# Moving one sigmoid row and its scan from SBUF into PSUM, with five page buffers and three new engine orders

**Profile.** One profiled execution on the slowest core, in us unless ns is written; L12 is line 12 of the kernel. 1 busy time (PEld: TensorE's weight loads), 2 busy tenths in 40 slices (PEclk: granted clock), 3 DMA queues, 4 the chain that ended last, 5 costly groups with the idle time before them and its releaser, 6 DMA issues.

```text
span 966.2 us, 11765 instructions; the slowest of 8 cores (958.4 to 966.2 us)
## 1 busy us (share of the span) xinstructions
PE 915.0 (95%) x4074; PEld 675.8 (70%) x4074; DVE 652.8 (68%) x532; ACT 490.0 (51%) x519; POOL 135.8 (14%) x83
## 2 busy tenths in 40 slices
PE   3999999999999999999889899999999989899997
PEld 1788888888888888666666766776566655666774
DVE  5744433444334446867699568899988878688996
ACT  3422222222122223564655358777777667577775
POOL 5100000000000005234489010000000007000000
PEclk9999999999999999999999799999999998799999
DMA  8622322222322223633445979999999999699993
GB/s 251 208 88 92 110 104 88 88 88 102 117 87 88 88 92 127 215 113 117 132 122 148 180 243 322 339 338 329 335 338 338 336 336 300 93 322 339 339 344 112
DMA packets 31722, 191.94 MB, mean 199 GB/s; under 512 B 5760, under 2 KB 6080, under 8 KB 10032
## 3 DMA queue, kind: packets, MB, share of 16 engines
q1 hardware_dynamic: 24992, 179.06, 56.4%
q0 software_dynamic: 2624, 9.33, 3.5%
q10 hardware_dynamic: 4048, 2.80, 1.6%
HBM read 189.87 MB, written 1.30 MB: 198 GB/s over the span
## 4 chain that ended last, share of the span: by engine, by line
PE 72%; DVE 9%; DMA 8%; issue 5%; ACT 4%; POOL 1%; ACTq 1%; DVEq 0%; POOLq 0%; SPq 0%
PE ps L535 42%; PE ps L608 22%; DMA w_raw<-weights 4%; DVE w_lo L1330 4%; DMA page<-cache_k,index 3%; ACT w_hi L948 2%; PE ps L619 2%; POOL page L1807 1%; DMA x<-xt 1%; PE ps L903 1%; DVE sg_p L1459 1%; PE ps L715 1%; PE ps L733 1%; DVE sg_m L1453 0%; PE ps L810 0%
## 5 line engine op out<-in xcount | busy, mean ns | idle before, releaser
L1330 DVE TENSOR_TENSOR w_lo<-w_raw,w_hi 128x2048 fp32r<-128x2048 f32 x107 | 244.2, 2291 | 62.4 <-ACT w_hi L948 61.6
L948 ACT ACTIVATE w_hi<-w_raw 128x2048 fp32r<-128x2048 f32 x107 | 204.2, 1913 | 119.0 <-PE ps L535 81.1
L535 PE MATMUL ps<-h_hi,w_hi 128*128 128x512 f32 x480 | 193.9, 404 | 16.7 <-DVE h_lo L1336 15.9
L535 PE MATMUL ps<-h_hi,w_lo 128*128 128x512 f32 x480 | 191.3, 399 | 0.0
L535 PE MATMUL ps<-h_lo,w_hi 128*128 128x512 f32 x480 | 191.0, 398 | 0.0
L1330 DVE TENSOR_TENSOR w_lo<-w_more,w_hi 128x2048 fp32r<-128x2048 f32 x57 | 129.6, 2288 | 17.5 <-ACT w_hi L948 17.0
L608 PE MATMUL ps<-w_hi,n_hi 128*96 128x512 f32 x312 | 124.7, 400 | 9.4 <-DVE n_lo L1568 5.7
L948 ACT ACTIVATE w_hi<-w_more 128x2048 fp32r<-128x2048 f32 x57 | 109.1, 1917 | 28.7 <-PE ps L608 19.4
L608 PE MATMUL ps<-w_hi,n_lo 128*96 128x512 f32 x312 | 123.2, 395 | 0.0
L608 PE MATMUL ps<-w_lo,n_hi 128*96 128x512 f32 x312 | 122.5, 393 | 0.0
L535 PEld LDWEIGHTS ps<-h_hi,w_hi 128*128 128x128 f32 x480 | 91.1, 190 | 42.1 <-issue 21.5
(11 more groups left out here) (215 smaller groups left out, 1140.1 us busy)
## 6 DMA issues: line engine op xcount, KB each, us to landing
w_raw<-weights SPq DMA_DIRECT2D x109, 1024.0 KB, 11.2
w_more<-weights SPq DMA_DIRECT2D x60, 1024.0 KB, 16.2
x<-xt ACTq DMA_DIRECT2D x4, 512.0 KB, 11.3
w_raw<-weights SPq DMA_DIRECT2D x2, 512.0 KB, 7.6
con<-consts SPq DMA_DIRECT2D x1, 384.0 KB, 8.6
out_y<-x_tok SPq DMA_DIRECT2D x2, 192.0 KB, 2.3
out_k<-k_t ACTq DMA_DIRECT2D x1, 256.0 KB, 10.2
s_conv<-state POOLq DMA_DIRECT2D x1, 240.0 KB, 8.2
```

Of the source, the lines that this page charges most:

```text
L535: ins = pe.matmul(slot(o), wt[:, pair_slot(u), w], mv[:, k, 0:SEQ], start=first and n == 0, stop=last and n == 2)
L948: act.activation(w_hi[:, n % SPLIT, :], raw(u), ACT.Copy).then_inc(split_hi, 1)
L1330: dve.tensor_tensor(w_lo[:, n % SPLIT, :], raw(SPLITS[n]), w_hi[:, n % SPLIT, :].bitcast(F32), ALU.subtract).then_inc(split_lo, 1)
```

**Old kernel.**

| what | value |
|---|---|
| median of 3 runs (lowest, highest) | 964.41 us (961.46, 964.56) |
| the profiled execution, its span on the slowest core | 968.08 us, 966.2 us |
| busy over the span: PE, DVE, ACT, POOL | 95%, 68%, 51%, 14% |
| PE waits for DVE at L703 (turn of the weights), 400 to 640 us | 6.8 us in 3 waits |
| first issue into the four added weight buffers | 537.93 us |
| first matmul of the output projection | 554.35 us |

**Computes.**

```python
def sb_attend(q, k, v, bias, q_pos, k_pos):
    z = einsum('bqhd,bkhd->bhqk', q, k) / sqrt(d) + bias
    mask = k_pos[None, :] < q_pos[:, None]
    log_not = where(mask, log_sigmoid(-z), 0.0)
    after = cumsum(log_not, axis=3, reverse=True) - log_not
    a = where(mask, exp(log_sigmoid(z) + after), 0.0)
    return einsum('bhqk,bkhd->bqhd', a, v)

def layer(x):                       # two layers: attention, then a convolution
    x = x + 0.5 * swiglu_1(rmsnorm(x))
    x = x + mixer(rmsnorm(x))       # layer 0: sb_attend over prompt (512) or paged cache (512 past)
    x = x + 0.5 * swiglu_2(rmsnorm(x))
    return x + sigmoid(rmsnorm(x) @ wg) * (p @ wp)
```

**Modification.** The negated sigmoid is written back into the score's own PSUM bank, after the plain sigmoid has read it, and the running product goes over that bank. The product of both reads one operand from PSUM. Scores of a pair wait for the weights of two pairs before. The freed SBUF row is a page buffer: four key pages are in flight in place of two, each buffer takes a value page as soon as its last key page is reduced, and there are five places for value pages. The order of key and value tiles and the step lists of TensorE, ScalarE and VectorE are new; the ends of TensorE's list are shown.

```diff
-KV = (("k", 0), ("k", 1), ("v", 0), ("k", 2), ("k", 3), ("v", 1), ("k", 4), ("k", 5), ("v", 2), ("k", 6), ("k", 7), ("v", 3),
+KV = (("k", 0), ("k", 1), ("v", 0), ("v", 1), ("k", 2), ("k", 3), ("v", 2), ("k", 4), ("k", 5), ("v", 3), ("k", 6), ("k", 7),
       ("v", 4), ("v", 5), ("v", 6), ("v", 7))
 PE_STEPS = (
...
-    ("turned", 11), ("half", 30), ("out", 5), ("half", 31), ("value_t", 6), ("turned", 12), ("scores", 7),
-    ("sample", 0), ("turned", 13), ("value_t", 7), ("turned", 14), ("out", 6), ("turned", 15), ("out", 7),
+    ("out", 5), ("turned", 12), ("half", 30), ("value_t", 6), ("turned", 13), ("half", 31), ("out", 6), ("turned", 14),
+    ("value_t", 7), ("turned", 15), ("out", 7), ("sample", 0),
 )
...
-        value_pages = (page[:, 0, :], page[:, 1, :], page_2[:, :], page_3[:, :])
-        VALUE_PLACES = ((0, 1, 2, 3), (1, 2, 3, 2))
+        value_pages = (page[:, 0, :], page[:, 1, :], page_s[:, :], page_3[:, :], page_2[:, :])
+        key_pages = value_pages[0:PG]
+        VALUE_PLACES = ((0, 1, 2, 3), (4, 1, 2, 3))
...
                 if hp > 1:
-                    pe.wait_ge(sp_ok, 2 * hp - 2)
+                    pe.wait_ge(w_ok, 2 * hp - 2)
...
             def sigmoids(h):
                 act.wait_ge(z_mm, h + 1)
-                if h > 1:
-                    act.wait_ge(w_ok, h - 1)
-                act.activation(sg_m[0:QN, h % 2, :], ps[0:QN, score_bank(h), :], ACT.Sigmoid, scale=-1.0,
-                               bias=minus_bias[0:QN, h:h + 1]).then_inc(sm_ok, 1)
                 if h > 2:
                     act.wait_ge(wt_mm, h - 2)
-                act.activation(sg_p[0:QN, h % 3, :], ps[0:QN, score_bank(h), :], ACT.Sigmoid,
-                               bias=vec[0:QN, COL_BIAS + h:COL_BIAS + h + 1]).then_inc(sp_ok, 1)
+                z = ps[0:QN, score_bank(h), :]
+                act.activation(sg_p[0:QN, h % 3, :], z, ACT.Sigmoid, bias=vec[0:QN, COL_BIAS + h:COL_BIAS + h + 1]).then_inc(sp_ok, 1)
+                act.wait_ge(sp_ok, h + 1)
+                act.activation(z, z, ACT.Sigmoid, scale=-1.0, bias=minus_bias[0:QN, h:h + 1]).then_inc(sm_ok, 1)
...
             def later_product(h):
                 dve.wait_ge(sm_ok, h + 1)
-                row = sg_m[0:QN, h % 2, :][:, ::-1]
+                row = ps[0:QN, score_bank(h), :][:, ::-1]
                 dve.tensor_tensor_scan(row, row, zero_row, 1.0, ALU.mult, ALU.max).then_inc(scan_ok, 1)
...
-                dve.tensor_tensor(p, p, sg_m[0:QN, h % 2, 1:SEQ], ALU.mult).then_inc(w_ok, 1)
+                dve.tensor_tensor(p, p, ps[0:QN, score_bank(h), 1:SEQ], ALU.mult).then_inc(w_ok, 1)
...
-            gather(page[:, 0, :], cache_k, 0, page_got[0])
-            gather(page[:, 1, :], cache_k, 1, page_got[1])
+            gather(key_pages[0], cache_k, 0, page_got[0])
+            gather(key_pages[1], cache_k, 1, page_got[1])
+            pool.wait_ge(qn_ok, 2)
+            gather(key_pages[2], cache_k, 2, page_got[2])
+            pool.wait_ge(qb_mm, NS)
+            gather(key_pages[3], cache_k, 3, page_got[3])
             for g in range(NS * PG):
...
+                n = g % PG
+                pool.wait_ge(page_got[n], 16 * (g // PG + 1))
+                pool.tensor_tensor(key_pages[n], key_pages[n], q_bc[:, :], ALU.mult).then_inc(kq_ok, 1)
                 if g:
                     pool.wait_ge(zs_ok, g)
-                    if g + 1 < NS * PG:
-                        gather(page[:, (g + 1) % 2, :], cache_k, g + 1, page_got[(g + 1) % 2])
+                    n = (g - 1) % PG
+                    if g + 3 < NS * PG:
+                        gather(key_pages[n], cache_k, g + 3, page_got[n])
+                    else:
+                        gather(value_pages[n], cache_v, n, page_got[n])
```

More of the change, by code:

```diff
@@ L134 @@
     ("half", 0), ("half", 1), ("half", 2), ("half", 3), ("query_t", 0), ("sums", 0), ("half", 4), ("spread", 0),
[L135 to L142, removed]
-    ("turned", 11), ("half", 30), ("out", 5), ("half", 31), ("value_t", 6), ("turned", 12), ("scores", 7),
-    ("sample", 0), ("turned", 13), ("value_t", 7), ("turned", 14), ("out", 6), ("turned", 15), ("out", 7),
+    ("scores", 0), ("half", 5), ("sums", 1), ("half", 6), ("value_t", 0), ("half", 7), ("turned", 0), ("half", 8),
+    ("value_t", 1), ("turned", 1), ("half", 9), ("out", 0), ("half", 10), ("half", 11), ("scores", 1), ("sums", 2),
+    ("half", 12), ("half", 13), ("sums", 3), ("half", 14), ("turned", 2), ("value_t", 2), ("half", 15), ("turned", 3),
+    ("half", 16), ("out", 1), ("scores", 2), ("half", 17), ("later", 0), ("scores", 3), ("sums", 4), ("half", 18),
+    ("turned", 4), ("half", 19), ("sums", 5), ("turned", 5), ("value_t", 3), ("scores", 4), ("half", 20), ("out", 2),
+    ("turned", 6), ("half", 21), ("turned", 7), ("half", 22), ("half", 23), ("out", 3), ("turned", 8), ("scores", 5),
+    ("sums", 6), ("turned", 9), ("half", 24), ("half", 25), ("sums", 7), ("turned", 10), ("value_t", 4), ("half", 26),
+    ("half", 27), ("out", 4), ("scores", 6), ("half", 28), ("value_t", 5), ("turned", 11), ("scores", 7), ("half", 29),
+    ("out", 5), ("turned", 12), ("half", 30), ("value_t", 6), ("turned", 13), ("half", 31), ("out", 6), ("turned", 14),
+    ("value_t", 7), ("turned", 15), ("out", 7), ("sample", 0),
 )
@@ L147 @@
     ("hi", 2), ("query_factor", 0), ("square", 0), ("hi", 3), ("query_t", 0), ("key_factor", 0), ("square", 1),
[L148 to L156, removed]
@@ L157 @@
-    ("keys_stored", 0), ("turned", 10), ("sigmoids", 13), ("turned", 11), ("out", 5), ("hi", 10), ("value_t", 6),
-    ("turned", 12), ("sigmoids", 14), ("sigmoids", 15), ("sampled", 0), ("turned", 13), ("value_t", 7), ("out", 6),
-    ("turned", 14), ("turned", 15), ("out", 7),
+    ("table", 1), ("sigmoids", 0), ("sigmoids", 1), ("table", 0), ("key_factor", 1), ("value_t", 0), ("hi", 4),
+    ("turned", 0), ("value_t", 1), ("turned", 1), ("out", 0), ("square", 2), ("hi", 5), ("square", 3), ("table", 1),
@@ new lines @@
+    ("sigmoids", 2), ("table", 0), ("key_factor", 2), ("table", 1), ("sigmoids", 3), ("table", 0), ("key_factor", 3),
+    ("turned", 2), ("value_t", 2), ("hi", 6), ("turned", 3), ("square", 4), ("softplus", 0), ("out", 1), ("table", 1),
+    ("sigmoids", 4), ("sigmoids", 5), ("sigmoids", 6), ("square", 5), ("table", 0), ("weights", 0), ("key_factor", 4),
+    ("turned", 4), ("table", 1), ("sigmoids", 7), ("hi", 7), ("turned", 5), ("value_t", 3), ("sigmoids", 8),
+    ("table", 0), ("key_factor", 5), ("out", 2), ("turned", 6), ("table", 1), ("sigmoids", 9), ("turned", 7),
@@ new lines @@
+    ("square", 6), ("hi", 8), ("out", 3), ("turned", 8), ("sigmoids", 10), ("turned", 9), ("sigmoids", 11),
+    ("square", 7), ("table", 0), ("key_factor", 6), ("key_factor", 7), ("value_t", 4), ("hi", 9), ("out", 4),
+    ("turned", 10), ("table", 1), ("sigmoids", 12), ("keys_stored", 0), ("value_t", 5), ("turned", 11),
+    ("sigmoids", 13), ("sigmoids", 14), ("out", 5), ("turned", 12), ("sigmoids", 15), ("value_t", 6), ("turned", 13),
+    ("hi", 10), ("out", 6), ("turned", 14), ("value_t", 7), ("turned", 15), ("out", 7), ("sampled", 0),
@@ L162 @@
     ("lo", 2), ("evac", ("k", 0)), ("normed", 0), ("evac", ("k", 1)), ("sums", 0), ("lo", 3), ("keys", 0),
[L163 to L175, removed]
+    ("spread", 0), ("evac", ("v", 0)), ("product", 0), ("sums", 1), ("weights", 0), ("product", 1), ("page", 0),
@@ new lines @@
+    ("evac", ("v", 1)), ("weights", 1), ("page", 1), ("page", 2), ("keys", 1), ("lo", 4), ("evac", ("k", 2)),
+    ("spread", 1), ("out", 0), ("page", 3), ("evac", ("k", 3)), ("page", 4), ("sums", 2), ("product", 2), ("page", 5),
+    ("evac", ("v", 2)), ("sums", 3), ("weights", 2), ("page", 6), ("product", 3), ("weights", 3), ("keys", 2),
+    ("page", 7), ("evac", ("k", 4)), ("page_bias", 0), ("keys", 3), ("lo", 5), ("page_sums", 0), ("out", 1), ("lo", 6),
+    ("evac", ("k", 5)), ("page_weights", 0), ("product", 4), ("sums", 4), ("weights", 4), ("product", 5), ("keys", 4),
@@ new lines @@
+    ("weights", 5), ("evac", ("v", 3)), ("product", 6), ("sums", 5), ("weights", 6), ("product", 7), ("weights", 7),
+    ("product", 8), ("weights", 8), ("out", 2), ("lo", 7), ("evac", ("k", 6)), ("product", 9), ("weights", 9),
+    ("keys", 5), ("evac", ("k", 7)), ("out", 3), ("sums", 6), ("lo", 8), ("product", 10), ("weights", 10),
+    ("evac", ("v", 4)), ("sums", 7), ("product", 11), ("weights", 11), ("keys", 6), ("evac", ("v", 5)), ("keys", 7),
+    ("out", 4), ("lo", 9), ("product", 12), ("weights", 12), ("evac", ("v", 6)), ("product", 13), ("out", 5),
@@ L176 @@
+    ("weights", 13), ("product", 14), ("weights", 14), ("product", 15), ("weights", 15), ("evac", ("v", 7)), ("out", 6),
+    ("lo", 10), ("out", 7), ("sampled", 0),
 )
@@ L320, in build_program @@
         k_t, = stage_memory(0, ("k_t", [P, KD, SEQ], F32))
-        v_tok, q_tok, sg_m, sg_p, zs, ls, sps, runs = stage_memory(
```

(28 more changed lines are left out.)

**Predicted.** TensorE sets the pace in attention but waits, mostly for VectorE. About 11 us to be had, less 2.8 us of work moved ahead of the last tile, leaves near 8 us: 956.5 us, range 949 to 962.

**Outcome.** Faster: a run takes 0.76% less time than it did.

The changed kernel takes 955.37 us (952.93 to 962.97 in eight runs) where the kernel before takes 964.72 us (961.46 to 965.28) on the same chip. The medians differ by 9.35 us. The ratio over all these runs is 0.9924, with a 95% interval of 0.9900 to 0.9948, which is 7.3 us (5.0 to 9.6). It is faster.

The account below looks back on a forecast made before the run.

Parts of the forecast that it names:

- Scan and product short in PSUM: Attention stage, VectorE: with the scan in PSUM and one product operand there, they keep 1.21 and 0.68 us beside GpSimd.
- Early pages remove two of the waits: Page reductions stood ahead of two of TensorE's weight-product waits (6.8 us in all); four pages in flight should remove those.
- The key normalisation stays in SBUF and stays slow: VectorE's key normalisation in the attention stage: not moved to PSUM, so it was expected to stay slow.
- What counts is the earlier start of the weight stream, near 8 us; shortening the tail behind it brings less: Weight stream into the eight-buffer ring starts after the last key or value tile; its earlier start counts, near 8 us.
- 4 us for clock drops and waits for the pair outputs: TensorE before the last key or value tile: these add about 4 us to an estimate of 11 us to be had.
- The sample product moved last, with a wait of its own and a lower clock: TensorE before the projection: the 5.25 us product fills a 0.96 us wait but leaves its own wait and a lower clock.
- The slower side: Score banks held until the weight product is done make scores wait for VectorE; with a later last tile, 968 us; slower 0.07.

**Why the prediction was right in direction and size, and where its steps missed.**

**The outcome and its main cause.** The change was expected to save 8 us, to 956.5 us. By the medians it saved 9.35 us, to 955.37 us; by the ratio of 0.9924 it saved 7.3 us (5.0 to 9.6). TensorE's waits for the weight product fell from 6.8 to 1.4 us. The main cause is that VectorE's scan and weight product no longer compete with GpSimd. With one operand in PSUM they take 1.22 and 0.68 us where they took 1.67 and 1.39 us. With three key pages in flight, putting the row back into SBUF under the new orders took the kernel from 0.9943 to 1.0140 of the time before, 19 us worse. With GpSimd's arithmetic on the value pages then cut to one sixteenth it came back to 0.9929. In the kernel before, that cut alone gave 5.2 us. The cut also relieves VectorE's other instructions with two inputs in SBUF, and the row in PSUM was not tried under it. So 5.2 us is an upper size for the scan and product in the old orders.

**Scan and product short in PSUM: right.** Their times came out within 0.01 us of those read from quiet moments of the kernel before. By the Trainium skill ("SBUF — State Buffer", section "Who interferes with whom") a VectorE instruction with two inputs in SBUF contends with a GpSimd instruction that reads SBUF, and one with at most one such input, outside the two-port modes, does not. The runs agree: the row in SBUF with the zero row in SBUF gave scans of up to 3.42 us, the row in PSUM 1.22 us beside a running GpSimd sum.

**Early pages remove two of the waits: right, and they are needed for the gain.** The two waits of 1.71 and 2.45 us behind page reductions, 4.2 us, are gone with four pages in flight. With two pages in flight under the new orders the kernel is where it was (1.0008), as VectorE then idles 18.7 us ahead of the reductions and TensorE waits 5.76 us behind them. Three pages gave 0.9943 and four 0.9924, a difference inside the intervals. The 5.2 us of contention and these 4.2 us come near the measured gain, but that sum is an argument and not a measurement. Under the new orders the row in SBUF cost 19 us and the step down to two pages 8 us. And with GpSimd's arithmetic cut in both, the old orders stood at 0.9946 and the new ones, with three pages and the row in SBUF, at 0.9929: what the pages and orders bring by themselves is not shown, as the value store's issue of 3 to 5 us on every core weighs on the second. The row in PSUM under the old orders was not tried: there the scores of a pair stand ahead of the work that would free their banks.

**"The key normalisation stays in SBUF and stays slow": right in the main, but another instruction was left out.** On the mean of the cores it fell from 1.79 to 1.53 us, with single ones of up to 3.65 us against 0.74 us in quiet moments. With the row back in SBUF under the new orders it took as little (1.41 us on most cores), so the new orders and pages made the difference. What the prediction left out is the weight split's subtraction. It took 2.26 to 2.29 us before; in the changed kernel it met two GpSimd products and took up to 5.26 us; behind it stands the one product wait that is left, 1.4 us. With the row put back into SBUF it went back to 2.28 to 2.34 us on seven cores. The contention was not all removed: a part passed to another VectorE instruction with two inputs in SBUF.

**"What counts is the earlier start of the weight stream, near 8 us; shortening the tail behind it brings less": the term was too large and the rule was not borne out.** On the mean of the cores the stream into the added buffers starts 6.5 us earlier. It is 7.9 us on the four cores where the value store's issue stayed under 1.2 us, and 5.2 us on the other four. The projection starts 9.4 us earlier: the tail between them became 2.9 us shorter, which the forecast did not count. Behind the forecast stood 4 us for clock drops and waits for the pair outputs, a term with no row beside it: from 400 to 520 us the granted clock was 0.96 to 0.99 over the cores before and 0.99 to 1.00 after, while the 1.4 us behind a pair output stayed. The whole gain, 7.3 or 9.35 us, does not say which of the two sets the end, but the cores do. In the changed kernel's profile, cores 5, 6 and 7 start the stream 2.7 to 4.9 us after core 2, the projection 6.6 to 8.7 us after it, and end 6.7 to 9.8 us after it, all four at a granted clock of 0.95 from 760 to 940 us. The end followed the projection. From 560 to 760 us TensorE is busy for 195.1 of 200 us, beside a weight stream that keeps the DMA engines nearly full (share 0.99). In the two profiled executions the end gained 13.4 us on the mean of the cores; the profiled one of before was 3.4 us over its median, and where in the later stages those microseconds lie is open.

**The sample product moved last, with a wait of its own and a lower clock: right, and the clock differs by core.** It left a wait of 0.70 us where there were 0.96 us. Before, it took 3.70 us on six cores and 5.04 and 5.25 us on two. Moved last, it took 3.73 to 3.90 us on four cores, at a granted clock of 0.94 to 1.00, and 6.21 to 6.99 us on the other four, at 0.50 to 0.57. The tail from the stream's start to the projection is 10.1 to 10.3 us on the first four and 12.6 to 14.0 us on the others. After it the first projection matmuls take 0.63 us each, at a granted clock of 0.50 (1.2 GHz), and then 0.39 us at 1.00 (2.4 GHz), much as before.

**What the prediction did not see: the value store's issue.** The new order of ScalarE's steps puts the key store just ahead of the value store. The issue of the latter grew from 0.56 us to between 1.04 and 6.12 us by core, TensorE waited up to 4.35 us for the copy behind it, and the slowest cores were those that it hit (three of the four also had the longer tail). With the two steps swapped the issue was 0.56 us on every core again and the kernel reached 0.9882 of the time before, some 4 us better than the change, in intervals that overlap a little. So the closeness of the total is in part luck, as two misses pull against each other: this issue delayed the stream on half of the cores, and the shorter tail brought more than was allowed for.

**The slower side: it did not come.** Holding the score banks until the weight product is done could have made scores wait for VectorE, at 968 us. In the changed kernel TensorE has no wait at the scores. A long one came, of 10.3 to 12.1 us, only with the row back in SBUF, where it stood for a late key; with two pages in flight some cores had one of up to 2.1 us.

**What to carry to other kernels.**

Where VectorE and GpSimd work side by side, look for one VectorE instruction with two durations (here 0.68 and up to 4.96 us): putting one operand into PSUM made it short in every run here, while the contention moved on in part to another instruction with both inputs in SBUF. Here a tighter step order made the fix worth more and its absence cost more, so price each part inside the new order (19 us for the row and 8 us for the pages), not only in the old one (at most 5.2 us for the row). After reordering, look also at the issue times of DMAs on a computing engine's queue: a value store issued behind two stores of small pieces held ScalarE for up to 6.12 us, and on some cores only.

**What the runs showed of the hardware that was not expected.**

- The delay goes both ways: GpSimd's sum of 128x1024 took 2.40 us alone and 4.22 us where VectorE's subtraction ran for its first 2 us, and that subtraction 2.28 us alone and 5.26 us against GpSimd.
- A scan whose second operand is only a row of zeros is held up too, as long as both lie in SBUF: 1.21 to 3.42 us.
- The same DMA issue on ScalarE took 0.56 us as the first of three on all eight cores, and between 0.5 and 7.8 us over the cores and runs where the two stores of small pieces stood ahead of it. What decides between the cores stays open.
